# Decays read back from memory, triangular inverses on 32x32 blocks, and the query's projection first in its turn

### What does this kernel compute?

```python
gc = jnp.cumsum(chunks(g), axis=-1)
decay = jnp.exp(jnp.where(causal, gc[..., :, None] - gc[..., None, :], -jnp.inf))
kk = jnp.einsum('nbhid,nbhjd->nbhij', kc, kc)
tmat = jnp.eye(CHUNK, dtype=q.dtype) + jnp.where(strict, bc[..., :, None] * kk * decay, 0.0)
u = lax.linalg.triangular_solve(tmat, vc * bc[..., None], left_side=True, lower=True, unit_diagonal=True)
w = lax.linalg.triangular_solve(tmat, kc * (bc * jnp.exp(gc))[..., None], left_side=True, lower=True, unit_diagonal=True)
...
def step(state, inp):
    v_new = u_i - jnp.einsum('bhcd,bhde->bhce', w_i, state)
    o = jnp.einsum('bhcd,bhde->bhce', qd_i, state) + jnp.einsum('bhij,bhje->bhie', attn_i, v_new)
    state = state * gl_i[..., None, None] + jnp.einsum('bhcd,bhce->bhde', kd_i, v_new)
```

### Which lines change?

- **Decays.** The running sums of g are stored once, as 64 rows of 128 numbers, to a scratch tensor. For every head SP loads its eight rows, repeated over the 128 partitions, into one of two tiles `rg`. ACT then forms relu(gc_row - gc_column) chunk by chunk and exp of minus that. POOL's `log_decay`, PE's `decay` and `own_decay` go; the last chunk gets one POOL instruction.
- **Inverses.** POOL's masks go. The first level takes N unmasked and masks its 32-row result on DVE. The transposes of X into Y, and between levels 1 and 2, become 32x32 block transposes on DVE; those between levels 2 and 3 stay on PE with a quarter of the matrix. Level 2 works with 64 result rows. The 16x16 blocks are cut out on DVE by four instructions on 32 partitions and an addition.
- **Order.** The weights of a head come as query, key, value. The query's eight units are done in slots 0 to 2, three a slot; keys and values follow one a slot, so six value units lie at slots 17 to 22.

```diff
-                fills += [f"k{t}_0", f"k{t}_1", f"q{t}", f"v{t}_0", f"v{t}_1"] if t < HEADS else []
+                fills += [f"q{t}", f"k{t}_0", f"k{t}_1", f"v{t}_0", f"v{t}_1"] if t < HEADS else []
...
-                return slot + 1 if t < HEADS else -(-units_of(t) * (slot + 1) // SLOTS)
+                return min(3 * (slot + 1), slot + 9) if t < HEADS else -(-units_of(t) * (slot + 1) // SLOTS)
...
+                    def load_decay(h):
+                        if h >= 2:
+                            for g in range(NQ):
+                                sp.wait_ge(a_free[g], a_no(h - 2, ST_KK) + 1)
+                        sp.dma_start(flat(rg[h % 2]), g_dram[h * NT:(h + 1) * NT, :].rearrange("n t -> (n t)").unsqueeze(0).to_broadcast([P, T])).then_inc(S["rg_in"][h % 2], 16)
...
-                    def first_level(h):
-                        for g in range(NQ):
-                            pe.wait_ge(x_done[g], h + 1)
-                            transposes(h, ST_M1, g, lambda n: X[:, n, :])
...
                             if l == 1:
-                                pe.wait_ge(a_free[g], a_no(h, ST_M1) + 1)
-
-                                pe.wait_ge(S["dt_act"], h + 1)
+                                pe.wait_ge(y_first[g], h + 1)
...
-                    def level_x(h, l):
+                    def last_x(h):
                         for g in range(NQ):
-                            pe.wait_ge(y_done[g], (NL - 1) * h + l)
-                            transposes(h, ST_X1 + l - 1, g, lambda n: Y[h % 2][:, n, :])
+                            pe.wait_ge(y_done[g], (NL - 1) * h + 2)
+                            bank = fill_a(h, ST_X2, g)
+                            for n in range(GT):
+                                tr = pe.transpose(bank[0:PS, n * PS:(n + 1) * PS], Y[h % 2][0:PS, GT * g + n, 0:PS], ident[0:PS, 0:PS])
...
-                            units(pe, t, u + 5, u + 9)
+                            units(pe, t, u + 5, u + 7)
...
+                    def decay_offset(h, n):
+
+                        if n == 0:
+                            act.wait_ge(S["rg_in"][h % 2], 16 * (h // 2 + 1))
+                        elif n == LAST:
+                            act.wait_ge(S["dt_done"], 2 * h + 1)
+                        act.activation(rg[h % 2][:, n, :], rg[h % 2][:, n, :], ACT.Relu, bias=col(h, C_NG, n)).then_inc(S["rg_done"], 1)
...
-                    def level(h, l):
...
-                        pool.wait_ge(S["c_dve"], 3 * h + 1)
+                        pool.wait_ge(S["n16_done"], 5 * (h + 1))
...
+                        for k in range(P // 32):
+                            rows = slice(32 * k, 32 * k + 32)
...
+                            tt(N32[rows, :, :], N_[rows, :, rows], cst[rows, LEVEL0:LEVEL0 + 1, rows].to_broadcast([32, NT, 32]),
...
+                    def first_y(h, g):
...
+                        dve.transpose(quad(Y[h % 2], g).rearrange("p n d -> p (n d)"), quad(X, g).rearrange("p n d -> p (n d)")).then_inc(y_first[g], 1)
...
+                            tt(quad(R, g), lev_r(g), pairs, ALU.mult).then_inc(r_done[g], 1)
...
+                            for k in range(2):
+                                ins = dve.transpose(diag32(X, g, k, 32 * k), diag32(Y[h % 2], g, 2 * k, 64 * k))
```

More of the change, by code:

```diff
@@ L32 @@
 IDENT, LE, GT_, ONES, JSWAP, BLOCKS, LEVEL0 = range(7)
-NCONST = LEVEL0 + NL
-C_G, C_BETA, C_EG, C_ES, C_EGL, C_NB, C_HB = range(7)
+PAIR16 = LEVEL0 + 1
+NCONST = LEVEL0 + 2
+C_NG, C_BETA, C_EG, C_ES, C_EGL, C_NB, C_HB = range(7)
 NCOL = 7
@@ L78, with build_program @@
 AX = mybir.AxisListType.X
-def build_program(nc, a, out, y_dram):
+def build_program(nc, a, out, y_dram, g_dram):
     ctx = ExitStack()
@@ L1118, in build_program @@
             cin = {s: s5("cin_" + s, [P, CONV_K - 1 + T]) for s in "kv"}
-            cin["q"] = s5("cin_q", [P, QW])
+            cin["q"] = [s5(f"cin_q{n}", [P, QW]) for n in range(2)]
             kc = [s5(f"kc{n}", [P, T]) for n in range(3)]
             vc = s5("vc", [P, T])
-            acc_q = s5("acc_q", [P, OWN])
+            acc_q = [s5(f"acc_q{n}", [P, OWN]) for n in range(2)]
             qc = s5("qc", [P, OWN])
@@ L1127, in build_program @@
             Y = [s5(f"Y{n}", [P, NT, P]) for n in range(2)]
-            vb, N_, X, mb, rg = (s5(n, [P, NT, P]) for n in ("vb", "Nm", "X", "mb", "rg"))
+            vb, N_, X, mb = (s5(n, [P, NT, P]) for n in ("vb", "Nm", "X", "mb"))
+            rg = [s5(f"rg{n}", [P, NT, P]) for n in range(2)]
             R = s5("R", [P, NT, P // 2])
@@ L1467, in evict @@
                         else:
-                            act.wait_ge(w_used, tile_of_turn(h) + "kqv".index(s) + 1)
-                        if h and not half:
+                            act.wait_ge(w_used, tile_of_turn(h) + "qkv".index(s) + 1)
+                        if s == "q":
+                            if h >= 2:
+                                act.wait_ge(conv_ready[s], h - 1)
+                        elif h and not half:
                             act.wait_ge(conv_ready[s], h)
@@ L1569, in _ @@
                         if t == 0:
-                            decay(t)
+                            split_hi(act, tile + 2)
+                            for n in range(NT):
+                                decay_offset(t, n)
+                            for g in range(NQ):
+                                decay(t, g)
                             own_decay(t)
-                            split_hi(act, tile + 2)
+                            evict(t, "q", 0)
                             evict(t, "k", 0)
@@ L1588, in _ @@
                             l, second = (s - SLOT_LEVEL) // 2 + 1, (s - SLOT_LEVEL) % 2
-                            if b < HEADS and s >= SLOT_LEVEL and not second:
+                            if b < HEADS and s > SLOT_LEVEL and not second:
                                 level_r(b, l)
@@ L1592, in _ @@
                                 scaled(c, (s + 1) // 3)
-                            if b < HEADS and s >= SLOT_LEVEL and second and l < NL - 1:
-                                level_x(b, l)
+                            if b < HEADS and s == 7:
+                                even_columns(b)
+                            if b < HEADS and s == SLOT_LEVEL + 3:
+                                last_x(b)
+                            if t < HEADS and DECAY_SLOT <= s < DECAY_SLOT + NT:
+                                decay_offset(t, s - DECAY_SLOT)
+                            elif t < HEADS and s in (DECAY_SLOT + NT, DECAY_SLOT + NT + 1):
+                                decay(t, s - DECAY_SLOT - NT)
                             if t < HEADS and s == SLOTS - 3:
                                 tanh(t, "k")
-                            if t < HEADS and s == SLOTS - 1:
-                                decay(t)
                             if t < HEADS:
-                                if s == 9:
+                                if s == 3:
+                                    evict(t, "q", 0)
+                                elif s == 8:
                                     evict(t, "k", 0)
@@ L1701, in _ @@
                             scalings(t)
-                            level(t, 0)
                             for n in blocks_of_turn(t):
@@ L1734, in _ @@
                                     u += 1
[L1735 to L1739 removed]
+                                if b < HEADS and slot == SLOT_LEVEL + 3:
+                                    query_squares(b)
                 @block.vector
@@ L1891, in _ @@
                                 system(t, g)
-                            for g in range(NQ):
-                                blocks_system(t, g)
+                            blocks_system(t)
                             continue
@@ L2111, in _layout @@
     for h in range(HEADS):
-        for s in (1, 0, 2):
+        for s in range(3):
             parts.append(column_tile(s * HEADS * HD + h * HD))
```

267 lines of the change are left out of this document (139 added, 128 removed).

### What did one profiled run look like?

One profiled execution on the slowest core, in us unless ns is written; L12 is line 12 of the kernel. 1 busy time (PEld: TensorE's weight loads), 2 busy tenths in 40 slices (PEclk: granted clock), 3 DMA queues, 4 the chain that ended last, 5 costly groups with the idle time before them and its releaser, 6 DMA issues. The chain is left out here.

```text
span 800.0 us, 10481 instructions; the slowest of 8 cores (777.6 to 800.0 us)
## 1 busy us (share of the span) xinstructions
PE 677.3 (85%) x3704; PEld 538.8 (67%) x3704; DVE 497.1 (62%) x1255; ACT 314.6 (39%) x668; POOL 340.1 (43%) x218
## 2 busy tenths in 40 slices
PE   2867997199769788999999999999999998795954
PEld 2434997065645566977878878878788787584743
DVE  2266899996133158276657766677667664648544
ACT  3454505021432243252443534535345344543632
POOL 0053589152131348234264162450724326965552
PEclk9888887578779999699999999999999999899978
DMA  8746000014094213001001010000100101555260
GB/s 259 250 148 197 27 0 1 0 31 109 13 292 181 86 52 106 27 1 53 28 30 51 1 54 27 27 29 25 54 27 1 54 27 54 177 165 184 79 263 27
DMA packets 21524, 64.39 MB, mean 80 GB/s; under 512 B 7200, under 2 KB 7968, under 8 KB 20192
## 3 DMA queue, kind: packets, MB, share of 16 engines
q1 hardware_dynamic: 19888, 59.51, 22.5%
q10 hardware_dynamic: 1584, 4.21, 1.6%
HBM read 61.74 MB, written 0.79 MB: 78 GB/s over the span
## 5 line engine op out<-in xcount | busy, mean ns | idle before, releaser
L134 POOL TENSOR_TENSOR wL<-raw,wH 128x1024 fp32r<-128x1024 f32 x59 | 143.9, 2445 | 186.3 <-ACT wH L130 186.1
L139 PE MATMUL ps<-hH,wH 128*128 128x512 f32 (+1 forms) x320 | 130.9, 409 | 0.7 <-POOL wL L134 0.7
L1666 POOL TENSOR_TENSOR mb<-Nm,cst 128x512 f32<-128x512 f32 x48 | 67.7, 1431 | 140.4 <-DVE Nm L1789 139.6
L141 PE MATMUL ps<-hH,wL 128*128 128x512 f32 (+1 forms) x320 | 119.2, 372 | 0.0
L140 PE MATMUL ps<-hL,wH 128*128 128x512 f32 (+1 forms) x320 | 118.9, 371 | 0.0
L130 ACT ACTIVATE wH<-raw 128x1024 fp32r<-128x1024 f32 x67 | 70.4, 1057 | 51.7 <-PE ps L141 26.4
L139 PE MATMUL ps<-wH,hH 128*128 128x512 f32 x152 | 71.7, 472 | 18.7 <-POOL wL L134 14.0
L141 PEld LDWEIGHTS ps<-hH,wL 128*128 128x128 f32 x320 | 61.2, 191 | 10.9
L139 PEld LDWEIGHTS ps<-hH,wH 128*128 128x128 f32 x320 | 61.5, 192 | 8.2 <-POOL wL L134 1.1
L140 PE MATMUL ps<-wL,hH 128*128 128x512 f32 x152 | 65.6, 432 | 0.0
L140 PEld LDWEIGHTS ps<-hL,wH 128*128 128x128 f32 x320 | 61.7, 193 | 5.7
(11 more groups left out here) (392 smaller groups left out, 1418.7 us busy)
## 6 DMA issues: line engine op xcount, KB each, us to landing
raw<-in_w_dram SPq DMA_DIRECT2D x67, 512.0 KB, 4.0
wada<-in_wada_dram SPq DMA_DIRECT2D x8, 1024.0 KB, 6.7
wada<-in_wada_dram SPq DMA_DIRECT2D x2, 2048.0 KB, 17.8
xr<-in_x_dram ACTq DMA_DIRECT2D x5, 512.0 KB, 8.2
xr<-in_x_dram SPq DMA_DIRECT2D x3, 512.0 KB, 8.3
kc<-in_w_dram SPq DMA_DIRECT2D x2, 512.0 KB, 4.9
cst<-in_cst_dram SPq DMA_DIRECT2D x1, 640.0 KB, 10.4
s5b<-in_s5b_dram SPq DMA_DIRECT2D x1, 512.0 KB, 9.9
```

The lines of the kernel that those rows point to most:

```text
L134: ins = eng.tensor_tensor(wL[:, t % RS, :], raw_of(t), wH[:, t % RS, :].bitcast(F32), ALU.subtract)
L139: pe.matmul(dst, lh, rh, start=first, stop=False)
L141: return pe.matmul(dst, ll, rh, start=False, stop=last)
L1666: tt(quad(mb, g), quad(N_, g), cst[:, LEVEL0 + l:LEVEL0 + l + 1, :].to_broadcast([P, GT, P]), ALU.mult).then_inc(S["mb_done"], 1)
```

### How long did it take before?

| | |
|---|---|
| device time, three runs | 797.31, 798.51 and 852.12 us, median 798.51 us |
| the profiled execution | 801.76 us, span of its slowest core (core 3) 800.0 us |
| spans of the eight cores | 777.6 to 800.0 us; core 0: 796.7 us, core 3: 800.0 us |
| PE busy | 677.3 us, 85% of the span |
| DVE busy | 497.1 us, 62% |
| POOL busy | 340.1 us, 43% |
| ACT busy | 314.6 us, 39% |

### What did the forecast say?

PE's list sets the turn, DVE close behind: 51.6 - 5.4 + 3.2 - 2.0 = 47.4 us. Core 0: 796.7 - 1.5 + 3.8 - 25 - 4.2 - 10 = 759.8, plus 1.8, less 3.25: 758 us, range 744 to 779.

### What happened to the run time?

Change in run time: -4.4%.

| | before | changed |
|---|---|---|
| median, us | 801.51 (4 runs) | 763.21 (4 runs) |
| ratio, 95% interval | | 0.9555 (0.9518 to 0.9593) |
| profiled execution, and span of its slowest core | 801.76, 800.0 (core 3) | 764.39, 762.6 (core 6) |

What follows compares the result with a forecast made beforehand.

Steps and rivals of the forecast that it cites:

- What leaves PE: PE's list per turn: transposes, decay products, last chunk's product and level 2 shrink or go; 5.4 us, between 4.8 and 6.0.
- the decay products: PE's decay products in each turn, which the change removes: 1.89 us off PE.
- What comes back: New PE waits at values (1.3), first level (0.6 to 0.8), next keys (1.2): 3.2 us together; old waits of 2.0 go.
- The order: nothing: PE's units in a turn: the same 40, so moving them changes the cover, not the sum.
- the clock was a rival with 0.08: Granted clock halves in one turn, as on core 3; that turn costs 9.4 us more: 767; chance 0.08.
- Turn 0: Units start about 5.7 us earlier, but PE waits for the keys' SiLU anyway: 1.5 us earlier, +1 to -4.
- Turn 1: More units and POOL's power before its keys, removed work against them: 50.2 us; +3.8 on core 0, -5.6 on core 3.
- Keys of turn 7 to turn 8: Keys of turn 7 to turn 8's first unit: 15.3 us become 11.1, so -4.2.
- Turn 8: First unit to values: POOL's masks go, first level about 5.5 us earlier, shorter levels; -10 us, bounds -5 and -12.
- The rule on 32 partitions: DVE pieces starting in another group of 32 partitions wait for all earlier ones, so they were counted at full length.
- The 752 us of overlapping pieces: Kernel time if DVE's eight 32-partition pieces before the keys overlapped by 0.1 us each, giving back 6 us in all.
- The price of a transpose: DVE transpose of 128x512: taken at 0.65 us; rival that DVE sets the turn took 1.3, giving 781, chance 0.16.

Runs made afterwards that it cites:

- old order: Changed kernel with keys, query, values ordered again as in the kernel before (fills, units, ACT's and POOL's calls): 790.8 us, ratio 0.9921 to the kernel before.

### Why the prediction came out, point by point

That the total came near is in part luck. On average over the cores turns 2 to 7 gave 28.5 us, 3.5 more than forecast, and turn 8 up to its values 3.7, 6.3 less. Core 0, on which the sum was built, ended 45.5 us earlier and not 36.9, and another core was the slowest.

- **What leaves PE: 5.4 us a turn.** 5.05: PE's busy time from keys to keys falls from 50.09 to 45.04 us, in the windows of one turn before (core 3, PE alone) and of one after (core 6, all engines):

```profile
502.02:553.64 51.62, 50.09 (x332) 1.00 0.09 32
```
```profile
483.18:529.98 46.80, 45.04 (x308) 37.44 (x308) 37.88 (x127) 22.52 (x63) 11.66 (x9) 1.00 0.14 46
```

  The one term that was tested alone, the decay products, was taken at 1.9 and gave 1.8.
- **What comes back: 3.2 us, and 2.0 of old waits that go.** Both over-sized. PE's idle time in a turn was 1.53 us (51.62 less 50.09) and is 1.76: 0.94 at the values (1.3 taken), 0.39 at the first level (0.6 to 0.8), nothing at the keys (1.2), and 0.33 at the last level, which was not named. So the turn comes out as 51.62 - 5.05 + 0.23 = 46.8 us, not 47.4. A transpose of 128x512 at 0.65 us was right, the pieces at 32 partitions cost 0.31 instead of 0.28. DVE is busy for 37.88 of the 46.80 us, so it does not set the turn as a whole.
- **The order: nothing.** This step missed in its reason. Moving the units was priced by cover alone and the clock was a rival with 0.08 beside the whole. The runs show that the smaller products of the same change bring the clock down in every turn if short units stand between them, and the order is what keeps it up: 5.2 us a turn, 31 in six. That the number survived is luck: the forecast let the clock stand in turns 2 to 7 with no reason but that long units now lie where it fell in turn 1, and did not ask what the new level products do to it in every turn.
- **Turn 0: 1.5 us earlier.** On average over the cores it is 1.7 (286.5 to 284.8), on single cores from 12 earlier to 5 later, as the stages ahead end at another time in each run. The way there holds: the first units come 6.6 us earlier (5.7 forecast), and 5.0 of that is lost again before the keys. Missed: the taps of 7.9 us beside POOL, which were in the trace before as well.
- **Turn 1: +3.8 on core 0, -5.6 on core 3.** +5.1 and -3.7: 51.6 and 52.1 us instead of 50.2. The fall of the clock ahead of the keys is gone: on core 3 it is 1.00 from 315 us to the keys. The forecast of 1.00 for the whole turn does not hold: from 297 to 315 us it is 0.81 on core 3 and 0.91 on the others. PE's wait of 4.06 us for POOL's tile at the gate was in part foreseen ("some 2 us").
- **Keys of turn 7 to turn 8: 11.1 us.** 11.4.
- **Turn 8: 10 us less, bounds 5 and 12.** The step that failed. Unit to values fell from a mean of 50.8 to 47.1 us, on core 3 from 49.4 to 46.6: the first step of the levels came 1.5 us earlier and not 5.5, the rest took 2.3 less and not 4.5. I had taken POOL's masks as the cost of the front. That was misread from the earlier trace rows: PE's wait ends at 677.04 and the masks start at 676.95. Just ahead of them POOL had waited for ACT and split the tile that PE needed (POOL, core 3 of the kernel before):

```profile
674.64 2.35 POOL L134 TENSOR_TENSOR wL<-raw,wH 128x1024 fp32r<-128x1024 f32 x1 [2.66 <-ACT wH L130]
```

  The parts alone say the same: unit to values is 48.9 us on average with the masks gone and the old order, 47.8 with the masks kept and the new order. So the inverses without their masks are worth 1.9 by themselves, and the order, priced at nothing, 3.0. With the masks gone POOL still splits the tiles at 2.4 us each without much pause, and DVE's spread is held up beside it, as it was in the trace before (on core 3 the second of its two took 2.84 us there, and takes 2.86 now). Then the levels run partly at 1.2 GHz: on core 3 the granted clock is 0.55 and 0.50 from 655 to 665 us, and R of the first level takes 3.26 us, 2.00 in a steady turn. Where POOL's work is cut, unit to level is the 20 us that I had expected.
- **The rule on 32 partitions.** Four transposes of 32x128, each 0.30 us long, take 1.25 in a row, and each starts 0.01 to 0.03 us after the end of the one before; the two spreads ahead of them, on all 128 partitions, overlap by 0.08. That agrees with the Trainium skill, VectorE: DVE Perf Modes, section Two Vector instructions with no wait between them, by which an instruction that starts in another group of 32 partitions than the one before is held until all earlier ones have finished. The 752 us of overlapping pieces would have been wrong.
- **The price of a transpose.** One of 128x512 in f32 takes 0.69 us. By the estimate from VectorE: DVE Perf Modes of the Trainium skill, section The three transpose paths (311 ns for 128x128 in bf16), it was 1.24; the measurement decides.

### What carries over to other kernels?

When a change makes PE's products smaller in a stretch that waits on other engines, look at the granted clock of that stretch before anything else, and ask what else PE can do there: the same units, moved, were worth nothing before the change and 28 us after it. Two parts of a change can be worth almost nothing apart, so undo each alone, and both. And read a DVE instruction's duration where it runs beside POOL against where it runs alone; a wait that keeps them apart, tried by itself on the taps of turn 0, made the kernel some 5 us faster.

### What I had not expected of the hardware

- More work made the kernel faster: 2.6 us of dead columns a turn took 20 us off, through the granted clock (0.50 for some 10 us a turn without them, 1.00 with them).
- In the old-order windows PE is busy for 3.42 to 4.00 of 4.00 us where the clock falls to 0.50: in the row of busy times alone nothing was to be seen.
- DVE's two spreads take 1.28 us alone, 3.57 and 5.20 beside POOL's splits, and a tap 3.31 instead of 1.28. They are held up rather than slowed: the tap ends 1.08 us after the split that ran when it started, a spread 0.55.
